# Router taken from transposed logits, idle-bank products before the first gather, and a reordered tail in a one-core trunk kernel

## The diff under test

1. Router: the transposes of the first token tile go in ahead of the last output product; the logits are made transposed (16 x 256, router stationary), copied to SBUF, and turned and folded by two small products; the gain is put on `hn` by GpSimd and the row scale by ScalarE; the gather multiplies plain f32 `hn` (16 products) in place of the hi and lo parts (32 products); the gate difference goes behind the first one-hot.
2. `keep_busy(n)`: n products of 128x512 into bank 5, which nothing reads, at four places (6, 3, 9, 5).
3. Dense layer: the split of the next gate unit goes ahead of the multiply of this step.
4. Tail: the flag is loaded ahead of the last expert; the last output is split by halves, goes back into four banks, its squares are taken as each quarter is added, and it is stored in four pieces.

```diff
+            def keep_busy(n):
+                pe.wait_ge(lo_ready, U_MOE + 1)
+                for i in range(n):
+                    m.matmul(bank[5][:], op_hi[FILL_BUF[7]][:, 0, 0:P], whi[:, U_MOE % SPLIT, 0:512], start=True, stop=True)
...
-            out_rows(31)
+            out_rows(31, between=first_tile)
+            row_transposes(2)
+            row_transposes(3)
+            keep_busy(6)
             pe.wait_ge(router_hi, 2)
+            for h in range(2):
+                pe.wait_ge(fill_lo, int(FILL[6]) + h + 3)
+                for k in range(4 * h, 4 * h + 4):
+                    m.matmul(bank[4][0:2 * N_EXP, 0:SEQ], router[:, k, :], hi[:, k, :], start=k == 0, stop=False)
+                    last = m.matmul(bank[4][0:N_EXP, 0:SEQ], router[:, k, 0:N_EXP], lo[:, k, :], start=False,
+                                    stop=k == KC - 1)
+            last.then_inc(logitT_ready, 1)
+            keep_busy(3)
+            pe.wait_ge(pick_ready, 2)
+            pe.wait_ge(logitT_out, 1)
             for t in range(NT):
-                pe.wait_ge(fill_lo, int(FILL[6]) + 2 * t + 2)
-                sl = slice(P * t, P * (t + 1))
-                b = bank[4][:, 2 * N_EXP * t:2 * N_EXP * (t + 1)]
-                for k in range(KC):
-                    m.matmul(b, hi[:, k, sl], router[:, k, :], start=k == 0, stop=False)
-                    last = m.matmul(b[:, 0:N_EXP], lo[:, k, sl], router[:, k, 0:N_EXP], start=False, stop=k == KC - 1)
+                last = m.matmul(bank[6][:, N_EXP * t:N_EXP * (t + 1)], logT[:, P * t:P * (t + 1)],
+                                fold[0:2 * N_EXP, :], start=True, stop=True)
             last.then_inc(logit_ready, 1)
+            keep_busy(9)
             pe.wait_ge(member_ready, 1)
...
-                                last = one_pass(b[:, P * c:P * (c + 1)], hn_hi[:, t, cols], hn_lo[:, t, cols],
-                                                slot_oh[:, t, :], slot_oh[:, t, :], t == 0, t == NT - 1)
+                                last = m.matmul(b[:, P * c:P * (c + 1)], hn[:, t, cols], slot_oh[:, t, :].bitcast(F32),
+                                                start=t == 0, stop=t == NT - 1)
...
-                pe.wait_ge(hn_lo_ready, NT)
+                    pe.wait_ge(hn_ready, 28)
+                    keep_busy(5)
                 gather([[(oh_ready, ob + 1)], []])
...
-            g.tensor_tensor(hn_lo[:, 0, :], hn[:, 0, :], hn_hi[:, 0, :].bitcast(F32), ALU.subtract).then_inc(hn_lo_ready, 1)
+            for t in range(NT):
+                pool.wait_ge(x_out, 6 + 2 * t)
+                g.tensor_tensor(hn[:, t, :], X[:, t, :], gain[:], ALU.mult).then_inc(hn_gained, 1)
...
-                act.wait_ge(hn_ready, 26 + 2 * t)
-                a.copy(hn_hi[:, t, :], hn[:, t, :]).then_inc(hn_hi_ready, 1)
+                act.wait_ge(hn_gained, t + 1)
+                act.wait_ge(scale_ready, t + 1)
+                a.activation(hn[:, t, :], hn[:, t, :], ACT.Copy, scale=stat[:, 6, 3, t:t + 1]).then_inc(hn_ready, 2)
...
-            d.tensor_tensor(hn_lo[:, 1, :], hn[:, 1, :], hn_hi[:, 1, :].bitcast(F32), ALU.subtract).then_inc(hn_lo_ready, 1)
...
+                def back_last():
+                    pe.wait_ge(ohT_out, 1)
+                    for i in range(4):
+                        t, h = i // 2, i % 2
+                        b = bank[tb_bank(0, f"back{i}")][:].rearrange("p (c n) -> p c n", c=4)
+                        oneT = slot_ohT[:, P * t:P * (t + 1)]
+                        pe.wait_ge(ye_hi_ready, h + 1)
+                        m.matmul(b, oneT, ye_hi[:, 4 * h:4 * h + 4, :], start=True, stop=False)
+                        pe.wait_ge(ye_lo_ready, h + 1)
+                        m.matmul(b, oneT, ye_lo[:, 4 * h:4 * h + 4, :], start=False, stop=True).then_inc(tb_ready, 1)
...
-            sqrt_table()
-            act.wait_ge(x_final, 1)
-            for t in range(NT):
-                a.activation(hn[:, t, :], X[:, t, :], ACT.Square, accum_out=stat[:, 7, 0, t:t + 1]).then_inc(norm_ss, 1)
+            flag, output_hi = experts_act(0)
+            sqrt_table()
+            output_hi(N_EXP)
+            for q in range(4):
+                sum_squares(q, x_added, 4 + NT * 2)
+            with act.If(flag == 1):
+                experts_act(1)
...
-            split_hi(U_FFN + FFN_UNITS - 1)
+            split_hi(U_FFN + ffn_pos("G", 1))
```

More of the change, by code:

```diff
@@ L205, in tb_bank @@
     if use[:4] == "back":
-        return 7 - int(use[4]) % 2
+        return (7, 6, 2, 3)[int(use[4])]
     return 6 if use == "oneT" else 6 + int(use[-1]) % 2
@@ L257, in build @@
         small_T = prob[3][0:FOX_H, 0:SEQ]
-        hn_hi, hn_lo = (o[0][:].rearrange("p k n -> p (k n)").rearrange("p (t d) -> p t d", t=NT)
-                        for o in (op_hi, op_lo))
+        spare = [prob[0], prob[1], prob[2], probT[0]]
+        logT = prob[3][0:2 * N_EXP, 0:SEQ]
         xg_hi, xg_lo = op_hi[1][:, :, 0:P], op_lo[1][:, :, 0:P]
@@ L278, in build @@
         router = sb("router", [P, KC, 2 * N_EXP], F32R)
+        fold = sb("fold", [P, N_EXP])
         b_f = sb("b_f", [P, FOX_H])
@@ L344, in build @@
         consts = sem("consts")
+        scale_ready, tok_ready = sem("scale_ready"), sem("tok_ready")
         router_in, router_ready, router_hi = sem("router_in"), sem("router_ready"), sem("router_hi")
@@ L387, in build @@
         ye_hi_ready, ye_lo_ready = sem("ye_hi_ready"), sem("ye_lo_ready")
-        hn_hi_ready, hn_lo_ready = sem("hn_hi_ready"), sem("hn_lo_ready")
+        hn_gained, hn_again = sem("hn_gained"), sem("hn_again")
+        logitT_ready, logitT_out = sem("logitT_ready"), sem("logitT_out")
         slots_ready = sem("slots_ready")
         hn_saved = sem("hn_saved")
-        y_out, back_in = sem("y_out"), sem("back_in")
+        y_out, back_in, y_half = sem("y_out"), sem("back_in"), sem("y_half")
+        norm_over = sem("norm_over")
         rows_ready, rows_out, rows_in = sem("rows_ready"), sem("rows_out"), sem("rows_in")
-        x_final = sem("x_final")
         out_done = sem("out_done")
@@ L442, in y1, with load_flag @@
             return buf[KV_BUF][:, c, :]
+        def load_flag(engine):
+            engine.wait_ge(route_ready, 1)
+            return engine.value_load(over_i[0:1, 0:1], min_val=0, max_val=1)
         block = ctx.enter_context(nc.Block())
@@ L522, in _ @@
             expert_loads(0)
-            sp.wait_ge(route_ready, 1)
-            flag = sp.value_load(over_i[0:1, 0:1], min_val=0, max_val=1)
+            flag = load_flag(sp)
             with sp.If(flag == 1):
+                sp.wait_ge(x_added, 4 + 2 * NT)
+                sp.dma_start(hn[:], hn_rows.rearrange("(t p) d -> p t d", p=P)).then_inc(hn_again, 16)
                 expert_loads(1)
-            for t in range(NT):
-                sp.wait_ge(hn_ready, 30 + 2 * t)
-                sp.dma_start(out[0, P * t:P * (t + 1), :], hn[:, t, :]).then_inc(out_done, 16)
-            sp.wait_ge(out_done, 16 * NT)
+            for g in range(2 * NT):
+                t, cols = g // 2, slice(512 * (g % 2), 512 * (g % 2 + 1))
+                sp.wait_ge(hn_ready, 29 + g)
+                sp.dma_start(out[0, P * t:P * (t + 1), cols], hn[:, t, cols]).then_inc(out_done, 16)
+            sp.wait_ge(out_done, 16 * 2 * NT)
         @block.gpsimd
@@ L607, in _ @@
             load_gain(6, 22)
-            pool.wait_ge(hn_hi_ready, 1)
-            g.tensor_tensor(hn_lo[:, 0, :], hn[:, 0, :], hn_hi[:, 0, :].bitcast(F32), ALU.subtract).then_inc(hn_lo_ready, 1)
+            pool.wait_ge(gain_in, 16 * 3)
+            for t in range(NT):
+                pool.wait_ge(x_out, 6 + 2 * t)
+                g.tensor_tensor(hn[:, t, :], X[:, t, :], gain[:], ALU.mult).then_inc(hn_gained, 1)
+            pool.wait_ge(hn_gained, NT)
             load_gain(7, 28)
@@ L660, in square_piece @@
             def square_piece(t, cols, i):
-                return a.activation(hn[:, t, cols], X[:, t, cols], ACT.Square, accum_out=ss_part[:, t, i:i + 1])
+                return a.activation(spare[2 * t + i][:], X[:, t, cols], ACT.Square, accum_out=ss_part[:, t, i:i + 1])
             def norm_sqrt(n, t):
@@ L692, in sum_norm, with norm_fill_hi @@
                 norm_sqrt(n, 1)
-            def norm_fill_hi(n):
+            def norm_fill_hi(n, parts=range(4)):
                 if n < 7:
                     buf = op_hi[FILL_BUF[NORM_FILL[n]]]
-                    for g in range(4):
+                    for g in parts:
                         act.wait_ge(tr_ready, 4 * n + g + 1)
@@ L854, in _ @@
                 for j in (1, 2):
-                    split_hi(U_FFN + ffn_pos("G", j), it)
                     ffn_h2_hi(j - 1, 2 * it)
@@ L859, in _ @@
                     split_hi(U_FFN + ffn_pos("D", j - 1), it)
-            split_hi(U_FFN + FFN_UNITS - 1)
+                    split_hi(U_FFN + ffn_pos("G", j + 1), it)
             ffn_h2_hi(FFN_STEPS - 1)
@@ L905, in _ @@
                 sum_squares(q, x_out, 4)
+            norm_fill_hi(6, (0, 1))
```

(161 more changed lines are left out.)

4 lines of the change are left out of this document (removed).

## What the kernel has to compute

```python
def rmsnorm(x, g):
    y = x * lax.rsqrt(jnp.mean(x * x, axis=-1, keepdims=True) + EPS)
    return y * g

def moe_swiglu(h, w_router, w_gate_up, w_down):      # 256 tokens of 1024, 8 experts of 3584
    logits = t @ w_router
    top_val, top_idx = lax.top_k(logits, TOP_K)      # TOP_K = 2
    gates = jax.nn.softmax(top_val, axis=-1)
    combine = jnp.sum(jax.nn.one_hot(top_idx, N_EXPERTS) * gates[..., None], axis=1)
    for e in range(N_EXPERTS):
        y = y + combine[:, e:e + 1] * swiglu(t, w_gate_up[e], w_down[e])

# layer 0: x += attention @ w_out;  x += dense swiglu(rmsnorm(x))
# layer 1: x += attention @ w_out;  x += moe_swiglu(rmsnorm(x));  return rmsnorm(x, final_norm_g)
```

## The kernel as it stood

| | us |
|---|---|
| median of 3 runs | 1471.72 (1469.7 to 1471.96) |
| the profiled execution, time | 1471.91 |
| the profiled execution, span | 1470.0 |
| TensorE busy | 1424.3 (97%) |
| VectorE busy | 1156.0 (79%) |
| ScalarE busy | 949.9 (65%) |
| share of TensorE in the chain that ended last | 93% |

### Profiler output for the unedited kernel

The page is one execution under the profiler, slowest core; times in us unless marked ns, Lnnn a source line. Parts: engine busy times, 40 slices in busy tenths (PEclk is TensorE's granted clock), DMA queues, the critical chain, the costliest instruction groups (busy, mean ns, idle before and its releaser), DMA issues.

```text
span 1470.0 us, 20457 instructions
## 1 busy us (share of the span) xinstructions
PE 1424.3 (97%) x7657; PEld 1210.9 (82%) x7657; DVE 1156.0 (79%) x1024; ACT 949.9 (65%) x869; POOL 40.0 (3%) x70
## 2 busy tenths in 40 slices
PE   7999999999998899999999999999999999999995
PEld 6997999998987788888888888888888888888774
DVE  6675544456776788888988888888889888988995
ACT  5445444435456577777777777777777777777673
POOL 2000000000000100000000000000000000001100
PEclk9999999999999799999999999999999999999998
DMA  9644455555533799999999999999999999999991
GB/s 309 200 130 138 148 173 172 190 190 178 172 116 114 283 374 374 381 384 367 384 379 375 392 367 376 387 368 386 385 362 389 381 371 379 371 390 358 333 348 56
DMA packets 206779, 438.38 MB, mean 298 GB/s; under 512 B 7184, under 2 KB 54288, under 8 KB 206720
## 3 DMA queue, kind: packets, MB, share of 16 engines
q1 hardware_dynamic: 202592, 423.65, 79.3%
q0 software_dynamic: 4128, 13.93, 2.7%
HBM read 431.79 MB, written 5.77 MB: 298 GB/s over the span
## 4 chain that ended last, share of the span: by engine, by line
PE 93%; DVE 4%; ACT 2%; issue 1%; DMA 0%; DVEq 0%; ACTq 0%; POOLq 0%
PE bank L1747 29%; PE bank L1749 29%; PE bank L1748 28%; PE bank L2299 2%; DVE wlo L1033 1%; ACT whi L654 1%; PE bank L1866 0%; PE bank L2225 0%; PE bank L1904 0%; PE bank L1885 0%; PE bank L1930 0%; PE bank L1871 0%; PE bank L2201 0%; DVE X L1636 0%; DVE op_lo L1103 0%
## 5 line engine op out<-in xcount | busy, mean ns | idle before, releaser
L1033 DVE TENSOR_TENSOR wlo<-raw,whi 128x2048 fp32r<-128x2048 f32 x397 | 907.1, 2290 | 178.7 <-ACT whi L654 177.4
L654 ACT CAST whi<-raw 128x2048 fp32r<-128x2048 f32 x397 | 758.1, 1914 | 213.3 <-PE bank L1749 213.3
L1747 PE MATMUL bank<-whi,op_hi 128*128 128x512 f32 (+1 forms) x1176 | 443.2, 377 | 3.2 <-DVE op_lo L1385 1.6
L1749 PE MATMUL bank<-whi,op_lo 128*128 128x512 f32 (+1 forms) x1176 | 435.5, 370 | 0.0
L1748 PE MATMUL bank<-wlo,op_hi 128*128 128x512 f32 (+1 forms) x1176 | 434.9, 370 | 0.0
L1747 PEld LDWEIGHTS bank<-whi,op_hi 128*128 128x128 f32 x1176 | 222.2, 189 | 45.2 <-DVE wlo L1033 3.9
L1749 PEld LDWEIGHTS bank<-whi,op_lo 128*128 128x128 f32 x1176 | 222.0, 189 | 38.4
L1748 PEld LDWEIGHTS bank<-wlo,op_hi 128*128 128x128 f32 x1176 | 222.3, 189 | 35.7
L1747 PE MATMUL bank<-whi,h2T_hi 128*128 128x512 f32 x544 | 214.6, 394 | 3.6 <-DVE wlo L1033 2.6
L1749 PE MATMUL bank<-whi,h2T_lo 128*128 128x512 f32 x544 | 212.5, 391 | 0.0
L1748 PE MATMUL bank<-wlo,h2T_hi 128*128 128x512 f32 x544 | 212.5, 391 | 0.0
(11 more groups left out here) (309 smaller groups left out, 800.9 us busy)
## 6 DMA issues: line engine op xcount, KB each, us to landing
raw<-in_w_gate_up_moe_dram SPq DMA_DIRECT2D x223, 1024.0 KB, 7.1
raw<-in_w_down_moe_dram SPq DMA_DIRECT2D x109, 1024.0 KB, 7.1
raw<-in_w_gate_up_dense_dram SPq DMA_DIRECT2D x22, 1024.0 KB, 5.2
raw<-in_w_down_dense_dram SPq DMA_DIRECT2D x11, 1024.0 KB, 4.9
raw<-in_w_in_a_dram SPq DMA_DIRECT2D x10, 1024.0 KB, 13.2
raw<-in_w_out_dram SPq DMA_DIRECT2D x8, 1024.0 KB, 5.0
raw<-in_w_kv_shared_dram SPq DMA_DIRECT2D x6, 1024.0 KB, 5.2
raw<-in_w_mem_kv_dram SPq DMA_DIRECT2D x4, 1024.0 KB, 6.3
```

Source lines behind the costliest of these rows:

```text
L654: a.copy(whi[:, c % SPLIT, :], src).then_inc(hi_ready, 1)
L1033: d.tensor_tensor(wlo[:, c % SPLIT, :], src, whi[:, c % SPLIT, :].bitcast(F32), ALU.subtract).then_inc(lo_ready, 1)
L1747: m.matmul(dst, sh, mh, start=start and i == 0, stop=False)
L1749: last = m.matmul(dst, sl, mh, start=False, stop=stop and i == n - 1)
```

## Forecast, written ahead of the run

Experts and dense layer were taken as bound by TensorE, with gains in serial stretches: 6.9 us from output product to experts, 2 and 2.5 us in the tail, 0.5 us dense; 1471.7 - 11.9 = 1459.8 us, range 1455.5 to 1465.5 us.

## Timing with the edit

The edit saved 1.3% of the run time.

The changed kernel takes 1451.52 us (median of 4 runs, 1451.36 to 1452.76) against 1471.84 us (median of 4 runs, 1469.7 to 1472.75): a ratio of 0.9866, 95% interval 0.9849 to 0.9883, or 20.3 us less. The profiled execution took 1451.6 us and its span is 1449.9 us, 20.1 us under that of before. TensorE's busy time hardly moved, 1424.3 to 1421.1 us; the gain is time between products and products at half clock, less what 23 added products into the idle bank take.

The account below looks back on a forecast made before the run.

Parts of the forecast that it names:

- the dense layer's order: Dense layer: the new order of splits was claimed to give 0.5 us.
- The tail: Last product to the store: 2 us from the early flag load, some 2.5 us from squares, banks and split.
- loading the flag early: Tail: flag load and branch held VectorE for 3.85 us; the load goes early, the branch stays: 2 us.
- The half-early split and the four banks: Tail: together with squares taken quarter by quarter, claimed to give some 2.5 us more.
- From the last output product to the first expert: Serial stretch through the router: gather starts about 2.5 us earlier and itself takes 3.4 us less.
- the 39 products of 475 to 480 us: Full-clock scale for the gather: 39 products in 4.22 us, so 16 plain f32 products take about 3.5 us.
- all of the clock's return: Gather and first expert: if padding holds the clock, the gather saves 3.4 us and the experts about 2 us.
- The experts: Start of the experts: about 2 us gained from half clock, about 1 us returned as a wait.
- 2 us of half clock: Start of the experts: half clock lasted some 4 us and cost about 2 us, to be regained.
- 1 us of waiting: Experts: VectorE, no longer hidden behind a slow TensorE, returns about 1 us as a wait for a split unit.
- The strongest way to the other side: Router: clock falls anyway, 23 padding products cost 9.9 us on the path: 1474.6 us; no separate chance given.

## Looking back

### Why the forecast of 1459.8 us was wrong

The direction was right, the place of the gain was not. 11.9 us were forecast and 20.3 us measured (1471.84 us to 1451.52 us), and the time lay 4 us below the range. The two profiles differ by 20.1 us. Stretch by stretch, what they show beyond the forecast is 4.3 us in the dense layer, 1.8 us in the experts, 1.5 us in the tail and 1.0 us of scatter at the start; between the last output product and expert 0 it is 0.4 us less than forecast.

**The step that failed: the dense layer's order, priced at 0.5 us.** It is worth 5.3 us: with that order alone the kernel before took 1465.96 us and not 1471.28 us (ratio 0.9965, 0.9953 to 0.9978). This is the main cause of the miss and one of the three large parts of the gain. In the kernel before, VectorE did the first multiply ahead of the split that TensorE needed next. TensorE stood for 2.98 us, then ran its products every 0.21 us in place of every 0.12 us for 3.5 us; both together cost 4.8 us. In the last step of the layer it waited 1.0 us for another split, of which 0.5 us is left after. Between the two, the steps of that loop had an output product between the multiply and the split, which hid it. The trace's list of waits had the first one, 3.0 us once, and the forecast left it without a place; the page's row of the clock hides the fall, as its slices are 37 us long and this one still reads 9.

**The tail: 4.5 us forecast, 6.0 us measured in the traces.** The forecast gave 2 us to loading the flag early. VectorE's idle time behind the last add did fall by 2.1 us, from 3.85 to 1.77 us, but the load is not the whole of it: with the load put back behind the adds and squares the idle time was 2.75 us, and the tail took some 0.6 us longer. (That kernel took 1453.65 us, 2.1 us more by the medians, but 1.9 us of it had come before the tail in its trace, in code that the edit does not touch.) So the size forecast for this row came out partly by luck; what took the other 1.1 us of idle time off is open. In all, 1.8 us went up to the end of the last adds, 3.4 us between there and the gain products, and 0.9 us behind them. The half-early split and the four banks stand in the first of these. In the second, two squares of 1 us each, which had run serially behind VectorE's branch, are taken under the adds. No run takes these pieces apart, so their share of the tail is argued from the timelines and not shown.

**From the last output product to the first expert: 5.9 us forecast (2.5 + 3.4), 5.5 us measured.** The gather began 2.1 us earlier and not 2.5 us, and its stretch shrank by 3.4 us, as forecast (the 39 products of 475 to 480 us that served as a scale were transposes and the router's narrow products, so the fit of that figure is partly luck). But the two terms hide two errors. The steps ahead of the gather gained more than forecast: without the 23 products into the idle bank the gather began 3.1 us earlier than before, and these products, which stand ahead of the real ones, took back 1.0 us, for which the sum had no term. And the forecast put all of the clock's return down to the padding. Without it the kernel took 1453.35 us, 1.8 us more (0.7 us by the traces), and not some 5 us more. The clock then fell for 3.3 us only, and it was back before expert 0 began. The plain f32 gather does that: put alone into the kernel before, where the idle time ahead of it was as long as ever, that gather took 5.52 us in place of 7.06 us, and expert 0 began at full clock. What each step of the router brought was not run alone.

**The experts: 1 us forecast (2 us of half clock, less 1 us of waiting), 2.8 us measured.** Both terms were there: the nine products at half clock, 1.9 us, are gone, and a new wait of 0.92 us for a split unit came at 490 us, 1.2 us with the slower product behind it. Missing from the sum were the adds of stored rows in the last expert: two waits of 1.3 us for the split behind them gave way to four hold-ups of some 0.3 us when one tile was added at a time, 1.7 us less in all. No run has this part alone. The last 0.4 to 0.5 us gathers evenly over the other experts, at no single place.

**The scatter of the start, 1.0 us**, is in the difference of the two profiles, and was in no forecast.

**The strongest way to the other side**, padding on the path at half clock, did not come: in the changed kernel the clock stayed at 1.00 from 475 to 485 us. A part of it is real, though: the products hold back the gather by 1.0 us.

So the 20.1 us between the two profiles are, in short: 4.8 us from the dense layer up to the output product (5.2 us in the layer itself, of which 0.4 us was given back behind it; 5.3 us by the medians, shown by that order alone), about 6 us of the tail (of which the flag's early load is 0.6 us), about 5.5 us between the output product and the experts (the padding's part is 0.7 to 1.8 us of it, by leaving it out), 2.8 us in the experts and 1.0 us of scatter.

### What to carry to other kernels

Before sizing a reordering in a loop, look up its first and its last turn: an engine that sits idle behind a wait may have a piece of work in its queue that another engine needs first, and at the ends of a loop nothing may hide that. A single long wait for a split, in a loop whose other turns have none, points there. A stall of TensorE is to be priced with the half clock that follows it, where the trace shows one: here 3.0 us of idle time cost 4.8 us in all, while two waits of 1.3 us in the last expert left the clock at 1.00. Parts that mend the same loss do not add up: put alone into the kernel before, the products into the idle bank brought 2.8 us and the plain f32 gather 1.6 us, but taken out of the changed kernel the products cost only 0.7 to 1.8 us, since the gather there brings the clock back too. Such products hold the clock, but they are queued ahead of the real ones and can delay them.

### What the runs showed of the hardware

TensorE's granted clock fell while the engine was busy: with the old router's products of 8 and 16 columns, which follow each other without a gap, it went to half (1.2 of 2.4 GHz) at 479.6 us in the kernel before with idle-bank products added, and at 479.0 us in the kernel before with the plain f32 gather. In the kernel before itself the same products ran at full clock, and the fall came at 480.2 us, as the last of them ended. Ahead of the first of them TensorE had waited 0.78 us in each. And it stayed at half through 7.06 us of back-to-back fp32r products of 128 columns, while plain f32 products of the same size, for the same results, brought it back inside a gather of 5.52 us. The Trainium skill, page "TensorE: Matmul & The Clock Gate", section "What's actually happening", says that the gate follows how busy the array has recently been. The returns under wide products agree with it; the old gather, busy by the profile all through and still at 0.50, shows that the profile's busy share alone does not tell when the clock returns.

A cast of 16 elements on VectorE took 1.25 us and ended together with a GpSimd subtraction over 128x1024, and 0.17 us once GpSimd was elsewhere. The Trainium skill, page "GPSIMD Engine Reference", section "Specifications", lists GpSimd's SBUF interfaces as shared with VectorE, with contention for VectorE instructions in a 2-port perf mode or with two SBUF inputs; the two durations agree with such contention. The cast has one input, and no run here tells in which mode it ran.
